# Splitting the convolution weights a stage earlier, and the weight sums as 64 small transfers in two stages

### What does this kernel compute?

```python
hn = rms_norm(x, g_pre_mix)
(aq, ak, av, aqi, aki, awi, dqkv, dbeta, dalpha, dgate, sz, sxbc, sdt) = split_cols(hn @ w_in, IN_SIZES)
o_a = attn_fn(aq, ak, av, aqi, aki, awi)            # top 256 keys by the indexer's score, then attention
dqkv = silu(causal_conv(dqkv, dn_buf, dn_conv_w))   # 768 channels, width 4
sxbc = silu(causal_conv(sxbc, ssm_buf, ssm_conv_w) + ssm_conv_b)  # 1024 channels
o_b, dn_s = gated_delta_rule(...)                   # chunked scan, state 64 x 64 per head
y, ssm_h = ssd_scan(...)                            # chunked scan, state 128
x = x + rms_norm(concat([o_a, o_b, o_c]) @ w_out, g_post_mix)
# cross-attention, then the ConvFFN:
gate = causal_conv(hn @ w_gate, ffn_buf, ffn_conv_w)
x = x + rms_norm((silu(gate) * (hn @ w_up)) @ w_down, g_post_ffn)
```

### Which lines change?

- The 14 weight tiles of cf are split in fp: SyncE loads 28 pieces of 256 KB into the idle out buffers, Pool splits them between its own tiles, SyncE stores both halves. cf loads halves in all three spans. What SyncE did in fp is issued by ScalarE, and ScalarE issues the stores of the activation halves in np.
- The ring of rows lies on the right side of SBUF and lives through ix and cf; ix keeps q, rel and rs in it. The first rows of cf are loaded at the end of ix, after its last score matmul.
- The eight weight-sum transfers are cut into 64 of 704 KB, each issued once the one before has landed: 32 by Pool in ix, where it had no work, and 32 in the scan, two in each pass.
- In the scan the transposition of the 8 decode rows and their stores go from the front to the end. The convolution's output has three buffers where it had two.

```diff
+                def store_halves(i):
+                    act.wait_ge(c_lo, i.t + 1)
+                    for n, src in enumerate((hi, lo)):
+                        act.dma_start(A["hn_halves"][n, :, :, bass.ts(i.t, P)], src[:, i.u].bitcast(F32)).then_inc(c_half[i.u], 16)
+
                 def finish(i):
+                    store_halves(i)
                     wait(act, c_store[i.u], i.k * 32)
                     for c, lo_, hi_, func in parts:
...
             def _(sp):
-                def load(i):
-                    sp.wait_ge(c_mm, N_CHUNKS * (i.t - 1))
-                    sp.dma_start(w[:, i.u], A["w_fm"][NC + i.t]).then_inc(c_w[i.u], 16)
-
-                def store(i):
-                    sp.wait_ge(c_raw, N_CHUNKS * (i.t + 1))
-                    sp.dma_start(A["a_fm"][i.t], raw[:, i.u]).then_inc(c_store[i.u], 16)
-                    sp.wait_ge(c_sub, N_CHUNKS * (i.t + 1))
-                    for x in range(2):
-                        sp.dma_start(A["halves"][x, i.t], half[:, x, 0:SEQ].bitcast(F32)).then_inc(c_half, 16)
-
                 sp.dma_start(N["masks"][:], A["masks"]).then_inc(N["c_masks"], 16)
...
+                def keep(n):
+                    j, cols = part_of(n)
+                    sp.wait_ge(c_split_2, 2 * (n + 1))
+                    for x, src in enumerate((top(n).bitcast(F32), low(n).bitcast(F32))):
+                        sp.dma_start(A["w_halves"][x, j, :, cols], src).then_inc(c_keep[n % 2], 16)
+
+                for n in range(2 * NC):
+                    j, cols = part_of(n)
+                    wait(sp, c_keep[n % 2], 32 * (n // 2))
+                    sp.dma_start(whole(n), A["w_fm"][j, :, cols]).then_inc(c_piece[n % 2], 16)
+                    if n:
+                        keep(n - 1)
+                keep(2 * NC - 1)
...
+                    if i.t + 2 < NA:
+                        act.dma_start(w[:, i.u], A["w_fm"][NC + i.t + 2]).then_inc(c_w[i.u], 16)
+                    act.dma_start(A["a_fm"][i.t], raw[:, i.u]).then_inc(c_store[i.u], 16)
+                    act.wait_ge(c_top, N_CHUNKS * (i.t + 1))
+                    act.wait_ge(c_sub, N_CHUNKS * (i.t + 1))
+                    for x in range(2):
+                        act.dma_start(A["halves"][x, i.t], half[:, x, 0:SEQ].bitcast(F32)).then_inc(c_half, 16)
...
             def _(pool):
-                for i in blocks[2:]:
-                    split_weights(pool, N, i)
-
-
-def stage_conv_features(nc, A, masks, sel):
+                for n in range(2 * NC):
+                    pool.wait_ge(c_piece[n % 2], 16 * (n // 2 + 1))
+                    pool.tensor_tensor(top(n), whole(n), N["one"][:].broadcast_to([P, G]), ALU.mult).then_inc(c_split_2, 1)
+                    pool.wait_ge(c_split_2, 2 * n + 1)
+                    pool.tensor_tensor(low(n), whole(n), top(n).bitcast(F32), ALU.subtract).then_inc(c_split_2, 1)
+                    if n % 5 == 4:
+                        split_weights(pool, N, blocks[n // 5 + 2])
+
...
+    def load(self, sp, A, spans, p, c, pieces):
+
+        slot = (2 * p + c) % self.BUFS
+        at, n = spans[p][0] + c * spans[p][1], spans[p][1]
+        for i in pieces:
+            x, k = i % 2, i // 2
+            sp.dma_start(self.rows[:, slot, x, k, 0:n].bitcast(F32), A["hn_halves"][x, :, k, at:at + n]
+                         ).then_inc(self.c_hn[slot], 16)
...
@@ -485,27 +525,13 @@
             @block.sync
             def _(sp):
                 def load_w(r):
-                    wait(sp, c_mm, 2 * (r - 1))
-                    if r < NC:
-                        wait(sp, c_keep[r % 2], 32 * (r // 2))
-                        sp.dma_start(w[:, r % 2], A["w_fm"][r]).then_inc(c_w[r % 2], 16)
-                    elif r < ROUNDS:
-                        sp.wait_ge(c_keep[r % 2], 32 * (NC // 2))
+                    if r < ROUNDS:
+                        wait(sp, c_mm, 2 * (r - 1))
                         for x, part in enumerate((w_hi, w_lo)):
                             sp.dma_start(part[:, r % 2].bitcast(F32), A["w_halves"][x, r % NC]).then_inc(c_back[r % 2], 16)
 
-                def keep(r):
-                    if r < NC:
-                        sp.wait_ge(c_low, PARTS * (r + 1))
-                        for x, part in enumerate((w_hi, w_lo)):
-                            sp.dma_start(A["w_halves"][x, r], part[:, r % 2].bitcast(F32)).then_inc(c_keep[r % 2], 16)
-
...
+                sp.dma_start(extra[:], A["extra"]).then_inc(c_extra, 16)
                 load_w(0)
-                load_rows(0, 0, range(PIECES))
+                load_rows(0, 1, range(PIECES))
                 load_w(1)
-                sp.dma_start(extra[:], A["extra"]).then_inc(c_extra, 16)
                 sp.dma_start(sel.target[:], A["targets"]).then_inc(c_goal, 16)
-                load_rows(0, 1, range(PIECES))
-                keep(0)
                 for r in range(ROUNDS):
                     p, j = r // NC, r % NC
-                    keep(r + 1)
-                    if r + 2 < ROUNDS:
-                        load_w(r + 2)
+                    load_w(r + 2)
...
-
-            @block.gpsimd
-            def _(pool):
-                pool.memset(one[:], 1.0).then_inc(c_one, 1)
-                pool.wait_ge(c_one, 1)
-                for r in range(NC):
-                    pool.wait_ge(c_w[r % 2], 16 * (r // 2 + 1))
-                    for h in range(PARTS):
-                        a = w[:, r % 2, h * G:(h + 1) * G]
-                        top = w_hi[:, r % 2, h * G:(h + 1) * G]
-                        pool.tensor_tensor(top, a, one[:].broadcast_to([P, G]), ALU.mult).then_inc(c_top, 1)
-                        pool.wait_ge(c_top, PARTS * r + h + 1)
-                        pool.tensor_tensor(w_lo[:, r % 2, h * G:(h + 1) * G], a, top.bitcast(F32),
-                                           ALU.subtract).then_inc(c_low, 1)
+                for u in range(3):
+                    sp.wait_ge(c_store[u], 16 * (UNITS // 3))
 
...
                     for k in range(KT):
-                        if p and c == 0 and k == 0:
-                            pe.wait_ge(c_back[r % 2], 32 * ((r - NC) // 2 + 1))
-                        if p == 0 and c == 0 and k % (KT // PARTS) == 0:
...
                 load_gate(0)
                 sp.dma_start(A["mixT"][PT], A["zeros"]).then_inc(c_st, 16)
-                sp.wait_ge(c_rows, 4)
-                sp.dma_start(A["r_qkv"].rearrange("i b x -> b i x"), rows[:, 0:6].rearrange("b (i c) p -> b i (c p)", c=2)
-                             ).then_inc(c_st, 16)
...
+                sp.wait_ge(c_rows, 4)
+                sp.dma_start(A["r_qkv"].rearrange("i b x -> b i x"), rows[:, 0:6].rearrange("b (i c) p -> b i (c p)", c=2)
+                             ).then_inc(c_st, 16)
...
                     here, nxt, prev = ok(t), ok(t + 1), ok(t - 1)
-                    Halves.sum_step(pool, A, c_sum, t)
                     if t == 0:
                         pool.wait_ge(c_c, 48)
...
                     if here:
                         ssd_xd(t)
                         scaled_values(t)
+                        Halves.sum_part(pool, A, c_sum, Halves.EARLY_PARTS + 2 * t + 1)
...
-                pe.wait_ge(c_fm, 16)
-                for i, bank in enumerate((b_1, b_2, b_3, b_a)):
-                    for c in range(4 * i, min(4 * i + 4, NC)):
-                        last = pe.transpose(bank[0:NB, bass.ts(c - 4 * i, P)], fm[:, c], m(M_ID))
-                    last.then_inc(c_turn, 1)
+
+                def flip_rows():
+                    pe.wait_ge(c_fm, 16)
+                    vl.wait(pe, PT - 1, "TT6")
+                    vq.wait(pe, PT - 1, "yz")
+                    vy.wait(pe, PT - 1, "yT")
+                    for i, bank in enumerate((b_1, b_2, b_3, b_a)):
+                        for c in range(4 * i, min(4 * i + 4, NC)):
...
+                sp.wait_ge(c_mm, len(items))
+                ring.load(sp, A, Halves.SPANS, 0, 0, range(ring.PIECES))
                 sp.wait_ge(c_st, 16 * 5)
                 sp.wait_ge(c_kept, 16 * 3)
 
@@ -1815,6 +1830,11 @@
                         last = pe.matmul(ps[5 - 4 * (b % 2) + c][0:NB, 0:w], wd[rows_of(b), b],
                                          rs[rows_of(b), b // 2, at:at + w], start=b < 2, stop=b >= NB - 2)
                 last.then_inc(c_sc, 1)
+
+            @block.gpsimd
+            def _(pool):
+                for d in range(Halves.EARLY_PARTS):
+                    Halves.sum_part(pool, A, c_sum, d)
...
@@ -3096,12 +3116,10 @@
     GROUPS = [(0, 3), (3, 2), (5, 2)]
     SOURCE = [("w_quarter", A11), ("w_quarter", A12), ("w_sum", S2), ("w_sum", S1), ("w_sum", S3),
               ("w_quarter", A22), ("w_sum", S4)]
-    SUM_STEPS = {1: [(S1, "w_quarter", A21, False), (S3, "w_quarter", A21, False)],
-                 4: [(S1, "w_quarter", A22, True), (S3, "w_quarter", A11, True)],
-                 7: [(S2, "w_sum", S1, False)],
-                 9: [(S2, "w_quarter", A11, True)],
```

(134 more changed lines are left out.)

34 lines of the change are left out of this document (11 added, 23 removed).

### Where does the old version spend its time?

One profiled execution on the slowest core, in us unless ns is written; L12 is line 12 of the kernel. 1 busy time (PEld: TensorE's weight loads), 2 busy tenths in 40 slices (PEclk: granted clock), 3 DMA queues, 4 the chain that ended last, 5 costly groups with the idle time before them and its releaser, 6 DMA issues. The chain is left out here.

```text
span 4083.1 us, 57573 instructions
## 1 busy us (share of the span) xinstructions
PE 3672.9 (90%) x20935; PEld 3163.7 (77%) x20935; DVE 2652.6 (65%) x4545; ACT 1829.3 (45%) x3099; POOL 453.5 (11%) x405
## 2 busy tenths in 40 slices
PE   8889696799786989878998999979999999989999
PEld 7889444799676978767984555569999999977877
DVE  3231695789664766657954775468788788855566
ACT  4542584688553655544651223333343344422223
POOL 0011002300232444320000320000000000000000
PEclk9999767899887988868998999989999999999999
DMA  5444504665346342414105333136767656547665
GB/s 179 154 140 154 143 8 150 211 230 179 95 141 146 98 101 92 103 57 110 33 17 190 119 121 113 52 105 210 224 202 209 182 171 196 168 149 284 221 255 199
DMA packets 367451, 603.23 MB, mean 148 GB/s; under 512 B 59269, under 2 KB 241469, under 8 KB 359613
## 3 DMA queue, kind: packets, MB, share of 16 engines
q1 hardware_dynamic: 354476, 518.87, 39.0%
q0 software_dynamic: 8064, 69.21, 7.1%
q10 hardware_dynamic: 4640, 11.61, 0.7%
HBM read 454.60 MB, written 214.88 MB: 164 GB/s over the span
## 5 line engine op out<-in xcount | busy, mean ns | idle before, releaser
L157 PE MATMUL all_p_bank<-fu_v_hi,fu_w_hi 128*128 128x344 f32 (+1 forms) x1848 | 594.2, 322 | 27.7 <-DVE fu_w_lo L3410 19.7
L157 PE MATMUL all_p_bank<-fu_v_hi,fu_w_lo 128*128 128x344 f32 (+1 forms) x1848 | 594.3, 322 | 0.0
L157 PE MATMUL all_p_bank<-fu_v_lo,fu_w_hi 128*128 128x344 f32 (+1 forms) x1848 | 593.3, 321 | 0.0
L157 PEld LDWEIGHTS all_p_bank<-fu_v_hi,fu_w_hi 128*128 128x128 f32 x1848 | 350.2, 189 | 32.2 <-DVE fu_w_lo L3410 23.3
L157 PEld LDWEIGHTS all_p_bank<-fu_v_lo,fu_w_hi 128*128 128x128 f32 x1848 | 350.5, 190 | 0.0
L157 PEld LDWEIGHTS all_p_bank<-fu_v_hi,fu_w_lo 128*128 128x128 f32 x1848 | 350.3, 190 | 0.0
L637 PE MATMUL cf_p_o<-cf_hi,cf_w_hi 128*128 128x344 f32 (+1 forms) x672 | 225.0, 335 | 59.3 <-POOL cf_w_lo L551 30.8
L2889 PE MATMUL mc_p_mix<-wt_w_out,mc_mix 128*128 128x512 f32 x544 | 257.1, 614 | 22.6 <-DMA wt_w_out<-in_w_out 11.0
L2007 ACT ACTIVATE sn_junk<-sc_score,sl_nfb 128x768 bf16<-128x768 f32 (+2 forms) x192 | 275.7, 1437 | 0.3 <-issue 0.2
L3410 DVE TENSOR_TENSOR fu_w_lo<-fu_w,fu_w_hi 128x1024 fp32r<-128x1024 f32 (+1 forms) x197 | 273.8, 1390 | 0.0
L3611 PE MATMUL all_p_bank<-all_hn_lo 128*128 128x512 f32 x836 | 227.6, 392 | 10.8 <-DVE fd_ring_lo L3884 10.8
(11 more groups left out here) (560 smaller groups left out, 8723.8 us busy)
## 6 DMA issues: line engine op xcount, KB each, us to landing
fu_w<-scratch_w_sum SPq DMA_DIRECT2D x264, 256.0 KB, 4.0
fu_w<-in_w_quarter SPq DMA_DIRECT2D x198, 256.0 KB, 4.0
scratch_w_sum<-in_w_quarter POOLq DMA_DIRECT2D x6, 5632.0 KB, 32.5
fd_ring<-scratch_act SPq DMA_DIRECT2D x48, 704.0 KB, 5.5
scratch_down_sum<-in_down_quarter POOLq DMA_DIRECT2D x24, 704.0 KB
all_hn<-scratch_act SPq DMA_DIRECT2D x24, 704.0 KB, 5.5
scratch_halves<-fp_half SPq DMA_DIRECT2D x14, 1024.0 KB, 7.7
cf_w_hi<-scratch_w_halves SPq DMA_DIRECT2D x28, 512.0 KB, 4.4
```

The costliest lines, as they stand in the source:

```text
L157: last = pe.matmul(out, a, b, start=k == 0, stop=k == n - 1)
```

### What were the times without the change?

| | before |
|---|---|
| time, median of 3 runs (lowest to highest) | 4088.63 us (4083.72 to 4098.12) |
| the profiled execution: its time / its span | 4084.86 us / 4083.1 us |
| busy share of the span: TensorE, VectorE, ScalarE, Pool | 90%, 65%, 45%, 11% |
| index stage: first instruction, and first of the stage after it | 438.1 us, 653.4 us |
| 500 to 600 us: VectorE busy, DMA engines' mean share, GB/s | 99.76 us, 0.03, 9 |
| 800 to 900 us (cf): TensorE busy, DMA share | 91.85 us, 0.65 |
| 1300 to 1400 us (sn): TensorE busy, granted clock, DMA share | 78.75 us, 0.78, 0.29 |
| weight sums: 6 copies or adds of a quarter, 5,632 KB each, median from issue to landing | 32.5 us |

### What was expected?

The prediction took TensorE as busy for nine tenths of the span, but waiting in the scan. From 4088.6 us it took 100 (scan), 25 (convolution) and 10 (rows, flip), added 30 (index): 3984 us, range 3915 to 4045.

### Faster or slower?

Change in run time: -4.6%.

The changed kernel took 3903.64 us (median of 4 runs, 3896.89 to 3912.85), the kernel before 4090.31 us beside it: ratio 0.9544, 95% interval 0.9515 to 0.9574.

The account below looks back on a forecast made before the run.

Parts of the forecast that it names:

- The main cause: Scan: after a pair of 5,632 KB transfers Pool idled 47.15 us until the next qkv tile landed; a pair cost 44.9 us.
- The step that failed in the scan: Scan: loss over eight transfers taken as 110 us, between 70.0 and 180 us; gain about 100 us after contention.
- 10 us for contention: Scan: 10 us of the 110 us loss left for contention, two 704 KB transfers staying in each pass.
- the lower bound: Scan: the 70.0 us that TensorE waited behind sn_kv, six times, as the least loss over eight transfers.
- The upper bound: Scan: 4 x 44.9 = 180 us, the cost of one pair of transfers taken for all eight.
- The convolution stage: Convolution: splitting weights beforehand removes 30.8 us of waits for Pool, less some waits for loads of ready halves: about 25 us.
- the moved splits: Key-feature stage: added splits and stores fit there, Pool being nearly idle; nothing counted for them.
- The late flip of the decode rows: Scan: flipping the decode rows later, together with earlier rows, is worth about 10 us.
- The price in the index stage: Index stage: 31 chained landings, 149 us hidden or 295 us holding the stage's end by 80 us; 30 us taken.

### Why was the prediction right in direction and short in size?

**The main cause was named and holds.** A weight-sum transfer of 5,632 KB delayed the next qkv tile of the scan; in pieces of 704 KB it doesn't. With the small sums alone put into the kernel before, it took 3962.0 us where the kernel before took 4097.4 us beside it (ratio 0.9670, 95% interval 0.9642 to 0.9699), and the 15 pass intervals of the scan fell from 684.6 to 546.3 us, those of the full change to 0.1 us. The qkv load, which had taken up to 48.8 us to land, took at most 6.2 us after the change. It is the size that counts, more than the stage: with all 64 small pieces in the scan the intervals took 570.2 us; with large transfers, half of them moved into the index stage, they took 611.8 us, and the index stage itself, its loads late, took 285.6 instead of 228.1 us. The pieces were always issued one behind another, the large transfers of that last kernel too. Whether small pieces issued all at once would do as well was not tried.

**The step that failed in the scan: a loss chosen between two bounds, the lower without the clock.** The prediction put the loss between the 70 us that TensorE waited and 180 us, four times the 44.9 us that one pair of transfers cost, took 110 us without a row for it, and kept back 10 us for contention. The passes gave 138.3 us. Idle time makes up 75.0 us of that, near the lower bound. The other 63.3 us are the same matmuls, slower: in the pass behind the issue of a pair of large transfers 280 matmuls took 51.2 us at a mean granted clock of 0.60, a mixture of 1.2 and 2.4 GHz, and 34.3 us at 1.00 in the pass before. The upper bound put the price of the costliest pair on all eight transfers. The lengths of all passes, in the trace of before, had the sum: its seven undisturbed passes took 34.7 to 36.9 us, 36.3 in the mean, and 15 of that are 544 us, an estimate, 140 us below the 684.6 us that the intervals took. The small pieces left the passes at 36.4 us in the mean, so the 10 us for contention were not needed.

The Trainium skill, "TensorE: Matmul & The Clock Gate", section "HAM oscillation — how this bites in real kernels", says that work behind a long wait for a DMA starts at the lower clock. The trace agrees for the 20 us behind the wait of 29.5 us, which ran at 0.50. But the 18 us before that wait ran at 0.54, and passes without a long wait ran at 0.80 too: one after the change, four with all 64 pieces in the scan. So the large transfers cost the 63.3 us, which the kernel with the small sums alone shows; how much of it came by way of the waits is open.

**The convolution stage: the wrong row.** The prediction took 25 us, from the 30.8 us that TensorE waited for Pool's splits, and so booked the waits at their own length. The first 14 rounds fell from 155.9 to 104.3 us, 51.5 us: 32.9 us of idle time, 18.6 us of slower clock. The pace of the rounds, 11.1 us each in the first span against 8.0 us in the second, stood in the trace of before and was the row to use. With the weights split in this stage again, and all else of the change kept, the rounds took 157.5 us. The stage gained 8 us more at its front, where rows were loaded earlier (its first store came 21.5 us after its start, not 29.6; 21.6 us in the kernel that kept the early rows and split in this stage), and 8 us in the later spans. There VectorE's waits for stores of a two-buffered tile are gone, but they were only 9 us of the stage's 34 us of such waits, and the third buffer was not tried alone.

**The key-feature stage is not free.** Nothing was counted for the moved splits; the stage grew by 29.4 us, and fell back to 177.2 us when the splits were taken out again. Pool split the convolution's pieces in turn with the key features' own weights, and each wait for a piece held these back: TensorE waited 19.4 us for them, in four places. The other 10 us are the same 840 matmuls at a clock of 0.90 instead of 0.95. So the move is worth 53 - 29 = 24 us by the stages.

**The projection stage gained 25 us, which was not counted.** The stores of the halves left the SyncE queue, where they had held it up for 143.7 us in waits for VectorE; TensorE's waits for normed rows fell from 32.8 to 12.8 us, ScalarE's for rows of x from 97.9 to 70.7 us. It is the only change in that stage, and was not tried alone; but the stage took 236 to 238 us in all four kernels that have it, and 261 and 264 us in the two that don't.

**The late flip of the decode rows loses.** Their transposition, moved from the front of the scan to its end, was taken with the early rows as a gain of 10 us. The end of the scan takes 54.5 us with it, and 42.1 and 46.1 us in two kernels without; the front is no shorter: a TensorE wait of 20.5 us for the decode rows became one of 18.9 us for the first qkv tile.

**The price in the index stage was too high, and for the wrong reason.** 30 us were taken for a stage held by the chain of 32 transfers. The last of them was issued 32 us before the stage ended: a transfer landed in 6.1 us (median), where the prediction had used rows of a busier stage with 9.5 us. The 12.7 us that the stage did lose lie in its first 80 us, where its own loads run beside the sums: TensorE waited 19.4 us for pages and 12.8 us for operands, 6.2 and 9.2 us before. With no sum in this stage, and all else of the change kept, it took 216.3 us.

By stages the forecast gain was too small by 31 us in the scan (131.0 - 100), 33 us in the convolution (67.7 - 25 - 10), 25 us in the projection and 17 us in the index stage (30 - 12.7), and too large by 29 us in the key features. That is 77 of the 82 us by which the gain was missed; the stages behind the scan, which nothing was changed in, are 6.4 us shorter.

### What carries over to other kernels?

Size a background transfer by what may stand behind it: here a piece that lands in 6 us left the loads beside it at 5 to 6 us, and one that lands in about 30 us held some of them for up to 24 us. Small pieces are not free everywhere: 32 of them cost the index stage 13 to 17 us, and four in each pass cost the scan 24 us more than two. A disturbed pass can cost more than its wait, here 138 us in all for 75 us of idle time; the lengths of all passes or rounds, disturbed against undisturbed, have both in them, and one pass or one wait has not. Work that is moved into an idle engine's stage must be laid against that engine's own deadlines there, not against its idle share.

### What did the runs show of the hardware that was not expected?

A load of 384 KB beside large transfers landed almost as late as they did: up to 48.8 us beside a pair, the second of which took 60.1 us, against 5.9 us (median). While that pair was under way (1254 to 1318 us of the kernel before), Pool's queue had 87.1% of the time of the 16 DMA engines and SyncE's 9.1%. The rows of the two queues (packets, MB, share):

```profile
q0 software_dynamic: 1440, 11.53, 87.1%
q1 hardware_dynamic: 2256, 1.57, 9.1%
```

The Trainium skill, "DMA: Bandwidth & Descriptors", section "Queues, rings and completion order", says that a DMA engine serves its queues in turn, a packet at a time. If so, the queue with small packets (0.7 KB in the mean here, 1.57 MB in 2256, against 8.0 KB) gets the small share for as long as the other has any, which would fit these landings. The size of the packets does not tell the large transfers from the small ones: in the passes of the changed kernel Pool's queue moved 21.63 MB in 2656 packets, 8.1 KB each. What differs is how much stands in the queue at a time. Whether the packets of the profile are those of that section, no run here shows, so the reason stays open.

At the start of the key features of the changed kernel, four of Pool's splits of 512 columns took 4.4 to 4.5 us while VectorE subtracted the whole of the normed rows in five instructions (239 to 261 us). The split before these four took 1.6 us, those afterwards 1.0 to 1.6 us. VectorE was held up too: its five subtractions took 4.4 us in the median, and 3.6 us in the kernel before, where Pool splits nothing beside them. The timeline of Pool:

```profile
243.69 4.52 POOL L462 TENSOR_TENSOR h_out_lo<-h_out,h_out_lo 128x512 fp32r<-128x512 f32 x1
248.17 4.39 POOL L460 TENSOR_TENSOR h_out_lo<-h_out,h_one 128x512 fp32r<-128x512 f32 x1
...
270.37 1.29 POOL L462 TENSOR_TENSOR h_out_lo<-h_out,h_out_lo 128x512 fp32r<-128x512 f32 x1
```
